# Taking the first eight experts of a head from 64 pair sums instead of 256

### Which function is being tuned?

```python
        v1, i1 = lax.top_k(s1, PEER_TOPK)          # s1, s2: (tokens, 8 heads, 128 keys), PEER_TOPK = 16
        v2, i2 = lax.top_k(s2, PEER_TOPK)
        cand = (v1[..., :, None] + v2[..., None, :]).reshape(PEER_CHUNK, PEER_HEADS, PEER_TOPK * PEER_TOPK)
        cidx = (i1[..., :, None] * PEER_NKEYS + i2[..., None, :]).reshape(...)
        top_s, pos = lax.top_k(cand, PEER_TOPK)
        eidx = jnp.take_along_axis(cidx, pos, axis=-1)
        g = jax.nn.softmax(top_s, axis=-1).astype(xc.dtype)
        u = expert_down[eidx]
        act = jax.nn.gelu(jnp.einsum("chkd,cd->chk", u, xc), approximate=False)
        vv = expert_up[eidx]
        return jnp.einsum("chk,chkd->cd", g * act, vv)
```

### What was edited?

The search of the keys is split: the eight largest of each half come first, their 64 sums give the first eight experts, and only then are the second eight keys of each half found and the 256 sums formed. The second eight experts are taken from the 256 sums as before, with the first eight sums replaced by the lowest value. The passes that turn a position into key numbers use 8 places instead of 16 for the first eight experts.

```diff
--- before.py
+++ after.py
@@ -124,6 +124,7 @@
         top1 = sb("top1", [P, 2, TOPK])
         top1_at = sb("top1_at", [P, 2, TOPK], u32)
         pairs = sb("pairs", [P, TOPK * TOPK])
+        first_pairs = sb("first_pairs", [P, EARLY * EARLY])
         pairs_left = sb("pairs_left", [P, TOPK * TOPK])
         best = sb("best", [P, ROUNDS, TOPK])
         pos = sb("pos", [P, TOPK], u32)
@@ -493,13 +494,18 @@
                 done.then_inc(topk_step, 1)
                 return taken[0]
 
-            def best_keys(r):
+            def first_keys(r):
 
                 values = scores[:, r]
                 first = [step(dve.max(top1[:, h, 0:8], values[:, h, :])) for h in range(2)]
                 for h in range(2):
                     dve.wait_ge(topk_step, first[h])
-                    step(dve.max_index(top1_at[:, h, 0:8], top1[:, h, 0:8], values[:, h, :]))
+                    last = step(dve.max_index(top1_at[:, h, 0:8], top1[:, h, 0:8], values[:, h, :]))
+                dve.wait_ge(topk_step, last)
+
+            def other_keys(r):
+
+                values = scores[:, r]
                 rest = [step(dve.match_replace(scores_left[:, h, :], top1[:, h, 0:8], values[:, h, :], LOWEST))
                         for h in range(2)]
                 second = []
@@ -511,29 +517,37 @@
                     last = step(dve.max_index(top1_at[:, h, 8:16], top1[:, h, 8:16], scores_left[:, h, :]))
                 dve.wait_ge(topk_step, last)
 
-            def best_pairs(r, part, values):
-
+            def add_pairs(target, n):
+
+                link(dve.tensor_tensor(target.rearrange("p (a b) -> p a b", b=n),
+                                       top1[:, 0, 0:n].unsqueeze(2).to_broadcast([P, n, n]),
+                                       top1[:, 1, 0:n].unsqueeze(1).to_broadcast([P, n, n]), ALU.add))
+
+            def best_pairs(r, part, values, n):
+
+                shift = 3 if n == EARLY else 4
                 link(dve.max(best[:, r, part], values))
                 link(dve.max_index(pos[:, part], best[:, r, part], values))
-                dve.tensor_scalar(pos_ab[:, 0, part], pos[:, part], 4, None, ALU.logical_shift_right)
-                link(dve.tensor_scalar(pos_ab[:, 1, part], pos[:, part], TOPK - 1, None, ALU.bitwise_and))
-                link(dve.tensor_tensor(lookup[:, :, part, :], iota[:, :].unsqueeze(1).unsqueeze(1).to_broadcast(
-                    [P, 2, EARLY, TOPK]), pos_ab[:, :, part].unsqueeze(3).to_broadcast([P, 2, EARLY, TOPK]), ALU.is_equal))
-                link(dve.tensor_tensor(lookup[:, :, part, :], lookup[:, :, part, :],
-                                       top1_at[:, :, :].unsqueeze(2).to_broadcast([P, 2, EARLY, TOPK]), ALU.mult))
-                link(dve.reduce_sum(picked[:, :, part], lookup[:, :, part, :], AX.X))
+                dve.tensor_scalar(pos_ab[:, 0, part], pos[:, part], shift, None, ALU.logical_shift_right)
+                link(dve.tensor_scalar(pos_ab[:, 1, part], pos[:, part], n - 1, None, ALU.bitwise_and))
+                found = lookup[:, :, part, 0:n]
+                link(dve.tensor_tensor(found, iota[:, 0:n].unsqueeze(1).unsqueeze(1).to_broadcast(
+                    [P, 2, EARLY, n]), pos_ab[:, :, part].unsqueeze(3).to_broadcast([P, 2, EARLY, n]), ALU.is_equal))
+                link(dve.tensor_tensor(found, found,
+                                       top1_at[:, :, 0:n].unsqueeze(2).to_broadcast([P, 2, EARLY, n]), ALU.mult))
+                link(dve.reduce_sum(picked[:, :, part], found, AX.X))
                 dve.scalar_tensor_tensor(expert[:, r, part], picked[:, 0, part], float(NKEYS), picked[:, 1, part],
                                          ALU.mult, ALU.add).then_inc(experts_ready, 1)
 
             for r in range(ROUNDS):
                 dve.wait_ge(scores_ready, r + 1)
-                best_keys(r)
-                link(dve.tensor_tensor(pairs[:, :].rearrange("p (a b) -> p a b", b=TOPK),
-                                       top1[:, 0, :].unsqueeze(2).to_broadcast([P, TOPK, TOPK]),
-                                       top1[:, 1, :].unsqueeze(1).to_broadcast([P, TOPK, TOPK]), ALU.add))
-                best_pairs(r, slice(0, EARLY), pairs[:, :])
+                first_keys(r)
+                add_pairs(first_pairs[:, :], EARLY)
+                best_pairs(r, slice(0, EARLY), first_pairs[:, :], EARLY)
+                other_keys(r)
+                add_pairs(pairs[:, :], TOPK)
                 link(dve.match_replace(pairs_left[:, :], best[:, r, 0:EARLY], pairs[:, :], LOWEST))
-                best_pairs(r, slice(EARLY, TOPK), pairs_left[:, :])
+                best_pairs(r, slice(EARLY, TOPK), pairs_left[:, :], TOPK)
                 dve.tensor_scalar(neg_peak[:, r:r + 1], best[:, r, 0:1], -1.0, None, ALU.mult).then_inc(peak_ready, 1)
 
             dve.wait_ge(gates_ready, ROUNDS)
```

### What does the profiler show before the change?

How to read it: one execution, slowest core, us unless ns; L and a number is a source line. 1 busy time by engine, 2 the same in 40 slices (tenths; PEclk the granted TensorE clock), 3 DMA queues, 4 the chain that set the end, 5 groups by cost and what they waited for, 6 DMA issues and landing times.

```text
span 205.3 us, 2060 instructions; the slowest of 8 cores (199.8 to 205.3 us)
## 1 busy us (share of the span) xinstructions
PE 102.7 (50%) x810; PEld 48.0 (23%) x810; DVE 82.3 (40%) x192; ACT 33.3 (16%) x56; POOL 80.6 (39%) x73
## 2 busy tenths in 40 slices
PE   0069999999884877654000007356500000664682
PEld 0049988743432213112000002011000000110110
DVE  1178544003073002946989990000159777100001
ACT  2186453124211202031030000000000000200001
POOL 1003134000000000077788887777777888600000
PEclk9999999999997555785555557955555555555555
DMA  3999999999999999999999999999999999999610
GB/s 58 277 318 331 358 322 334 338 339 322 284 323 338 358 294 300 355 280 285 291 339 315 320 334 307 321 301 349 305 328 344 335 337 320 331 330 310 241 45 26
DMA packets 17202, 61.31 MB, mean 299 GB/s; under 512 B 2052, under 2 KB 2308, under 8 KB 17192
## 3 DMA queue, kind: packets, MB, share of 16 engines
q0 software_dynamic: 9216, 33.56, 50.6%
q1 hardware_dynamic: 7832, 27.60, 41.6%
q10 hardware_dynamic: 144, 0.01, 0.1%
HBM read 61.04 MB, written 0.13 MB: 298 GB/s over the span
## 4 chain that ended last, share of the span: by engine, by line
DMA 26%; POOL 25%; PE 22%; issue 20%; DVE 2%; ACT 1%; POOLq 1%; SPq 0%; DVEq 0%
POOL ring L281 25%; DMA ring<-in_up,expert 21%; DMA ring<-in_stream 5%; PE psum L575 4%; PE psum L590 3%; PE psum L649 2%; PE psum L630 2%; PE psum L632 2%; PE psum L631 2%; PE psum L598 1%; PE psum L600 1%; PE psum L599 1%; POOLq L57 1%; PE psum L619 1%; PE psum L665 1%
## 5 line engine op out<-in xcount | busy, mean ns | idle before, releaser
L575 PE MATMUL psum<-ring,spread 128*32 128x256 f32 x256 | 32.0, 602 | 74.4 <-DVE spread L554 57.2
L281 POOL DMA_INDIRECT ring<-in_down,expert x32 | 32.5, 1015 | 60.6 <-DVE expert L525 51.2
L548 DVE SCALAR_TENSOR_TENSOR ring<-ring,x_wide 128x1024 f32<-128x1024 f32 x32 | 38.0, 1222 | 31.2 <-DMA ring<-in_down,expert 30.9
L281 POOL DMA_INDIRECT ring<-in_up,expert x32 | 40.4, 1264 | 9.7 <-issue 9.4
L575 PEld LDWEIGHTS psum<-ring,spread 128*32 128x32 f32 x256 | 6.8, 139 | 99.4 <-DVE spread L554 58.8
L225 POOL TENSOR_TENSOR lo<-ring,hi 128x1024 fp32r<-128x1024 f32 x3 | 7.2, 2397 | 27.4 <-ACT hi L301 27.4
L575 PE MATMUL psum<-ring,ffn_T 128*32 128x256 f32 x128 | 14.9, 575 | 5.6 <-DMA ring<-in_stream 5.0
L590 PE MATMUL psum<-h_T,ring 128*128 128x256 f32 x16 | 6.0, 556 | 12.2 <-DMA ring<-in_stream 12.2
L380 ACT ACTIVATE gelu<-dots,stats 128x16 f32<-128x16 f32 x2 | 0.6, 308 | 69.3 <-DVE ring L548 69.3
L560 DVE TENSOR_TENSOR x_att<-psum,gain_wide 128x256 f32<-128x256 f32 x1 | 0.4, 425 | 25.9 <-ACT ffn_squares L383 25.9
L301 ACT ACTIVATE hi<-ring 128x1024 fp32r<-128x1024 f32 x7 | 7.4, 1057 | 5.8 <-PE psum L600 4.5
(11 more groups left out here) (149 smaller groups left out, 137.1 us busy)
## 6 DMA issues: line engine op xcount, KB each, us to landing
ring<-in_stream SPq DMA_DIRECT2D x48, 512.0 KB, 18.1
x_T<-in_all_T SPq DMA_DIRECT2D x2, 512.0 KB, 8.6
squares_keys<-in_keys SPq DMA_DIRECT2D x2, 512.0 KB, 18.2
ring<-in_down,expert POOLq DMA_INDIRECT x32, 13.1
ring<-in_up,expert POOLq DMA_INDIRECT x32, 16.3
x_own<-in_residual SPq DMA_DIRECT2D x1, 128.0 KB, 18.1
out_x<-x_att SPq DMA_DIRECT2D x1, 128.0 KB, 1.7
mask<-in_hidden SPq DMA_DIRECT2D x1, 64.0 KB, 12.5
```

Source lines behind the costliest of these rows:

```text
L281: pool.indirect_dma_start(ring[:, g % RING, :], None, rows, bass.IndirectOffsetOnAxis(ap=expert[:, r, j:j + 1], axis=0)).then_inc(gathered ...
L548: dve.scalar_tensor_tensor(row, row, 1.0, x_wide[:, :, :].rearrange("p c n -> p (c n)"), ALU.mult, ALU.mult, accum_out=dots[:, r, j:j + 1] ...
L575: done = pe.matmul(target[c * OWN:(c + 1) * OWN, :], left, rows[:, c * QUARTER:(c + 1) * QUARTER], start=start, stop=stop)
```

### What were the times without the change?

| what | value |
|---|---|
| median of 3 runs | 209.34 us (208.03 to 209.99) |
| span of the profiled execution, slowest core | 205.3 us |
| spans of the 8 cores in it | 199.8 to 205.3 us |
| VectorE busy | 82.3 us (40%) |
| GpSimd busy | 80.6 us (39%) |
| TensorE busy (matmul) | 102.7 us (50%) |
| moved by DMA | 61.31 MB, mean 299 GB/s |

### Did it help?

The edit cost 1.6% of the run time.

The changed kernel took 211.27 us (median of 5 runs, 210.52 to 212.59) against 209.34 us, a ratio of 1.0156 with a 95% interval of 1.0084 to 1.0227. The changed kernel was timed twice more, in later sessions on one chip, beside new runs of the kernel before: 0.9934 (0.9837 to 1.0031), which rests on only three runs of the changed kernel, and 1.0147 (1.0074 to 1.0219). Two of three say about 1.5% slower, the third says no difference.

The account below looks back on a forecast made before the run. It took the DMA's moved bytes, an unchanged 61.31 MB, as the limit. Of 2.7 us sooner first experts only idle transfer time, 0.8 us, mostly filled, would count: 0.7 us less, 208.6 us, range 207.0 to 209.9.

Parts of the forecast that it names:

- The first experts come 2.7 us sooner: VectorE's round 0 expert search: first expert, written at 86.45 us, was to come about 83.8 us, 2.7 us sooner.
- The three passes over the sums: Sum, max and index over the pairs, cut from 256 elements to 64: 0.43 to 0.20 us each, 0.7 us for three.
- a look-up pass: Three lookup passes on VectorE, cut from 256 to 128 elements: 0.15 us less each, 0.45 us together.
- the removed replace, max and index passes: Finding the second eight keys, moved out of the way of the first eight experts: 1.55 us, from 81.80 to 83.35.
- Moved bytes are the limit, so only 0.8 us of idle transfer can be gained: DMA at 90 to 95 us moved 251 GB/s against 299 over the span: 0.24 MB missing, 0.8 us, mostly fillable.
- Elsewhere the earlier gathers only take bandwidth from round 1's weights, whose scores have slack: Outside the idle stretch, earlier gathers only take DMA bandwidth from round 1's weights; no gain or loss counted.
- The way to a slower time: Earlier gathers delay last weights and round 1's top keys, so dot products and ring slots come later: 210.7 us; over 1% slower 0.06.

### Why was the prediction wrong?

It said 208.6 us, a gain of 0.7 us, within 207.0 to 209.9 us; the kernel took 211.27 us, and beside the kernel before it was slower by 1.6%.

**The main cause.** The 64 gathers of a core go into a ring of 20 slots, and the first slot comes free with VectorE's first dot product of round 0. On four of the eight cores, 0 to 3, that dot product does not wait for gathered rows but for the search of round 1 (the second four heads), which stands ahead of it on VectorE. On those cores waits of ScalarE and VectorE in that search are long (up to 17 us for one) while GpSimd issues its first 20 gathers back to back, and for some us beyond (core 3 of the first trace of the changed kernel: the twentieth ended at 109.6 us, the scores of round 1 were copied at 114.8). The change starts the issue 2.4 us earlier, so the ring is full 2.4 us earlier, but the first dot product did not come earlier: it started at 118.4 to 120.2 us on average in three traces of the changed kernel, against 116.8 in the one of the kernel before. GpSimd then stands still for up to 16.5 us instead of 10.2, and the transfers run dry: between 95 and 150 us the DMA engines of these cores were idle for 5.4 to 6.8 us instead of 2.4. They had moved 0.55 to 0.67 MB more by 95 us (from 80 us on), and then moved 1.0 to 1.6 MB less until 150 us, in all 0.4 to 0.9 MB less; at the 299 GB/s of the whole span that is an estimated 1.2 to 3.0 us. These cores ended 2.3 us later, and one of them is nearly always the slowest. On the other four cores no such wait occurs, and they ended 1.9 us earlier.

With the new search kept and only the first gather put back to its old time, both halves return to about the old ends (205.2 and 203.8 us against 204.9 and 203.7), and the transfers of cores 0 to 3 were idle for 2.4 and 3.1 us in two traces. The first dot product still came at 118.7 and 117.6 us in these, so it is the distance between the filling of the ring and its freeing that the change lengthens; that it also makes the dot products themselves later rests on one trace of the kernel before. With a pause in GpSimd's issue behind the eighth gather the dot products of the four cores moved from 116 to 125 us to 105 to 108 us, and the cores ended 1.8 us earlier than in the changed kernel; the pause itself costs transfers (3.2 us idle on these cores, 2.3 us on the others), so the kernel was still at 1.006 of the kernel before.

**The first experts come 2.7 us sooner: right, a little less.** Measured 2.4 us. The three passes over the sums take 0.23 us where 0.20 was estimated and gave 0.6 us instead of 0.7; a look-up pass takes 0.29 us instead of 0.42, 0.4 us for three; the removed replace, max and index passes were worth 1.4 us and not 1.55.

**Moved bytes are the limit, so only 0.8 us of idle transfer can be gained: mis-sized.** The cores without long waits gained 1.9 us of the 2.4. The share of busy DMA time hid it. On core 4 before, that share was 0.91 from 85 to 90 us and 0.94 at 251 GB/s from 90 to 95 us; in the changed kernel, in the session that gave 1.0147, it reads as follows (stretch and length, busy us of PE, PEld, DVE, ACT and POOL, then granted clock, DMA share, GB/s):

```profile
80.00:85.00 5.00, 4.48 (x48) 1.33 (x44) 4.13 (x24) 0.38 (x1) 0.81 (x1) 0.64 1.00 342
85.00:90.00 5.00, 1.89 (x28) 0.55 (x28) 3.93 (x16) 1.02 (x1) 3.78 (x5) 1.00 0.97 329
90.00:95.00 5.00, 3.42 (x28) 1.46 (x22) 1.06 (x7) 1.53 (x5) 3.78 (x5) 0.54 0.99 300
```

The gain in 90 to 95 us is 49 GB/s for 5 us, a quarter of a megabyte and 0.8 us, as forecast; 80 to 85 us adds 29 GB/s (313 before), and 85 to 90 us loses 13 (342 before). On cores 4 to 7 what one core moved from 80 to 95 us was on average 4.50 MB before and 4.83 to 4.94 MB in three traces of the changed kernel, an estimated 1.1 to 1.5 us at 299 GB/s, and from 95 to 150 us it was the same (17.64 against 17.64 to 17.66 MB). The rest of the 1.9 us is not placed. Most of the shift passes through in the other direction too: with the first gather of the kernel before delayed by 2.8 us, these cores ended 2.4 us later than it does by itself.

**Elsewhere the earlier gathers only take bandwidth from round 1's weights, whose scores have slack: this is the step that failed.** The slack got no number, and only the slowest core of one execution, core 4, was looked at. There it exists: VectorE takes the scores at 93.98 us and starts the dot products at 103.70, and the 21st gather, the first to need a freed slot, is issued at 117.50.

```profile
93.98 0.49 DVE L499 MAX8 top<-scores 128x8 f32<-128x128 f32 x2 [4.04 <-ACT scores L369]
...
103.70 1.22 DVE L548 SCALAR_TENSOR_TENSOR ring<-ring,x_wide 128x1024 f32<-128x1024 f32 x1
...
117.50 1.99 POOL L281 DMA_INDIRECT ring<-in_up,expert  x1 [0.30 <-issue]
```

On cores 0 to 3 of the very same execution the dot products started at 112 to 119 us, and the 21st gather waited for the first of them. Core 3 of the kernel before:

```profile
119.43 1.22 DVE L548 SCALAR_TENSOR_TENSOR ring<-ring,x_wide 128x1024 f32<-128x1024 f32 x1
...
120.94 1.68 POOL L281 DMA_INDIRECT ring<-in_up,expert  x1 [10.21 <-DVE ring L548]
```

One look at another core would have shown VectorE's gaps and this wait, which makes round 1's search the limit there. The weights themselves were hardly later: the last packets of their queue ended at 88.5 to 90.4 us before and at 88.7 to 94.3 us in the three traces of the changed kernel, on average 0.3 to 1.6 us later.

**The way to a slower time was named, with 210.7 us, and held too unlikely (0.06).** It had the end right, slots that come free too late for the gathers, but the wrong reason: late weights. That its 210.7 us lies near the measured time is luck.

Two things stay open. Why the waits are long on these cores is not known. They come with GpSimd's issue of gathers and go with a pause in it, but the experiments do not tell issue from the landing of the gathered rows, and none put the dot products of round 0 ahead of the search of round 1. And the half of the chip with the long waits is the half whose traces hold fewer semaphore records (1,370 to 1,638 landings a core against 1,916 to 1,926; on the second chip it was cores 4 to 7), so the recording may have a part in it; no run here was made without it. The records are as few with the pause (1,439 to 1,597), where most of the long waits are gone. Whether the change costs 1.5% in every session is not sure either, as one comparison of three gave 0.9934; the two halves moved apart in that one too.

### What carries over to other kernels?

When the time is that of the slowest core, read the wait on the critical buffer on every core before trusting one core's slack: the slowest core of one execution had no trouble at the point where GpSimd stood still for 2 to 10 us on four others. A ring that is filled by one engine and freed by another has two ends, and filling it earlier gains nothing where the freeing is late; look at what stands ahead of the first freeing instruction in its engine's order. Cores that share a program can be limited by different things, so a change can help half of them and make the kernel slower.

### What did the runs show of the hardware?

- On cores 0 to 3, while GpSimd issued indirect gathers back to back and for up to 6 us beyond, VectorE stood still for up to 4.5 us (3.84 us on core 2 of the first trace of the changed kernel) ahead of the 256 sums, which wait only for semaphores that it raises itself; the same pair of instructions follows without a visible gap in round 0. ScalarE copied the scores up to 16 us after TensorE's key product had ended (94.7 and 111.0 us, core 3 with the first gather put back).
- GpSimd's gather took 0.94 us with no dot product beside it. Beside round 0's dot products, from the second one on, it took 1.99 us on cores 0, 2, 4 and 6 of the kernel before (core 4: 106 to 121 us), but 0.94 us on cores 1, 3, 5 and 7. The traces of the changed kernel split the same way, with some gathers of 0.94 us on cores 4 and 6. The Trainium skill, page "SBUF — State Buffer", section "Who interferes with whom", says that a VectorE instruction with two SBUF inputs contends with a GpSimd instruction that reads SBUF. The dot product has two such inputs; by that, the traces of the even cores agree and those of the odd cores do not, and why is open.
- One DMA engine can fall far behind the others: on core 6 of the profiled changed kernel the last increment of a gather's semaphore came 12 us after the one before it, late in the span. On cores 4 to 7 it was at most 5.3 us in every other trace of the two kernels. The Trainium skill, page "DMA: Bandwidth & Descriptors", section "Latency and other measured facts", says that two of the sixteen engines are usually slower when GpSimd writes the descriptors; no run here shows which engine it was.
